# RetNet + S5 decoder layer on 8 cores: state layout in DRAM, S5 set-up, order and engine of loads and stores

**Profile.** How to read it: one execution, slowest core, us unless ns; L and a number is a source line. 1 busy time by engine, 2 the same in 40 slices (tenths; PEclk the granted TensorE clock), 3 DMA queues, 4 the chain that set the end, 5 groups by cost and what they waited for, 6 DMA issues and landing times.

```text
span 1261.9 us, 31735 instructions; the slowest of 8 cores (1244.0 to 1261.9 us)
## 1 busy us (share of the span) xinstructions
PE 1044.6 (83%) x12388; PEld 764.6 (61%) x12388; DVE 530.8 (42%) x1028; ACT 398.6 (32%) x878; POOL 249.7 (20%) x249
## 2 busy tenths in 40 slices
PE   0237699366988789999789998699999999999995
PEld 0113457244644677778578876397777777777762
DVE  2766845265657546564334331132223322222232
ACT  1205475265554333443234432031112222111110
POOL 1527523233423322332211130000000000000000
PEclk9968899688988889999899999899999999999997
DMA  9957469964953954433993379523111122121101
GB/s 180 203 87 150 95 143 161 139 181 103 198 150 84 155 146 141 127 101 99 189 226 116 119 146 201 124 68 111 59 60 60 62 90 69 61 76 60 59 27 42
DMA packets 135233, 147.25 MB, mean 117 GB/s; under 512 B 61080, under 2 KB 96408, under 8 KB 135088
## 3 DMA queue, kind: packets, MB, share of 16 engines
q1 hardware_dynamic: 101312, 99.62, 26.5%
q0 software_dynamic: 33776, 45.62, 24.1%
HBM read 152.29 MB, written 38.54 MB: 151 GB/s over the span
## 4 chain that ended last, share of the span: by engine, by line
PE 60%; DMA 13%; DVE 9%; issue 6%; POOL 5%; SPq 3%; ACT 2%; another core or an unknown queue 1%; DVEq 1%; POOLq 0%; ACTq 0%
PE PS L1015 17%; PE PS L1025 17%; PE PS L909 4%; PE PS L887 4%; DMA arena<-w_down 3%; DVE arena L1345 3%; POOL arena L1891 3%; DMA arena<-hTd 2%; SPq L2152 2%; PE PS L604 2%; DMA arena<-ysd 2%; PE PS L868 2%; PE PS L584 2%; PE PS L1039 1%; DMA ysd<-arena 1%
## 5 line engine op out<-in xcount | busy, mean ns | idle before, releaser
L1015 PEld LDWEIGHTS PS<-arena 128*128 128x128 bf16 x4352 | 244.2, 98 | 3.3
L1015 PE MATMUL PS<-arena 128*128 128x128 bf16 x4352 | 245.6, 219 | 0.0
L1025 PE MATMUL PS<-arena 128*128 128x512 bf16 x960 | 211.2, 381 | 0.0
L1025 PEld LDWEIGHTS PS<-arena 128*128 128x128 bf16 x960 | 93.8, 98 | 110.8 <-issue 1.9
L1845 DVE TENSOR_TENSOR arena<-PS,arena 128x1024 f32<-128x1024 f32 x17 | 20.8, 1224 | 226.9 <-PE PS L1025 185.7
L1309 ACT ACTIVATE arena<-PS 128x512 bf16<-128x512 f32 x136 | 77.8, 594 | 110.9 <-PE PS L1015 70.3
L1317 ACT ACTIVATE arena<-arena 128x1024 bf16<-128x1024 f32 x17 | 18.0, 1057 | 298.9 <-DVE arena L1848 298.9
L2064 POOL TENSOR_TENSOR arena<-arena 128x1 f32<-128x1 f32 x17 | 9.3, 549 | 497.2 <-DVE arena L1852 497.2
L1092 ACT ACTIVATE arena<-PS,arena 128x128 bf16<-128x128 bf16 x256 | 93.0, 476 | 30.4 <-PE PS L557 23.1
L1819 DVE TENSOR_TENSOR arena<-arena 128x512 bf16<-128x512 bf16 x136 | 56.3, 423 | 98.5 <-ACT arena L1309 97.6
L584 PE MATMUL PS<-arena 128*128 128x512 bf16 x272 | 72.0, 425 | 21.7 <-DMA arena<-w_in 11.5
(11 more groups left out here) (191 smaller groups left out, 1474.9 us busy)
## 6 DMA issues: line engine op xcount, KB each, us to landing
arena<-xin SPq DMA_DIRECT2D x34, 512.0 KB, 6.5
arena<-k_rot SPq DMA_DIRECT2D x17, 512.0 KB, 5.2
x1d<-arena SPq DMA_DIRECT2D x17, 512.0 KB, 3.5
arena<-x1d SPq DMA_DIRECT2D x17, 512.0 KB, 4.7
yout<-arena SPq DMA_DIRECT2D x17, 512.0 KB, 3.0
arena<-w_in POOLq DMA_DIRECT2D x4, 2048.0 KB, 28.8
arena<-w_ada POOLq DMA_DIRECT2D x8, 1024.0 KB, 13.6
arena<-w_up POOLq DMA_DIRECT2D x8, 1024.0 KB, 33.6
```

Source lines behind the costliest of these rows:

```text
L1015: ins = e.matmul(bank(2 + i % 4)[:, fi * 128:(fi + 1) * 128], lhsT=wup[k][:, f * 128:(f + 1) * 128], rhs=hT2[T % 2][:, k, :], start=k == 0 ...
L1025: ins = e.matmul(bank(6 + hf), lhsT=hid2[T % 2][:, f, :], rhs=wdn(f)[:, hf * 512:(hf + 1) * 512], start=i == 0, stop=i == 31)
```

**Starting point.**

| what | us |
|---|---|
| median of 3 runs (lowest, highest) | 1267.71 (1267.07, 1268.7) |
| the profiled execution, its own time | 1263.51 |
| its span, slowest core | 1261.9 |
| spans of the eight cores | 1244.0 to 1261.9 |
| PE busy | 1044.6 (83%) |
| DVE busy | 530.8 (42%) |
| ACT busy | 398.6 (32%) |
| POOL busy | 249.7 (20%) |

**Task.**

```python
def hybrid_layer(x, c, r0, s0_re, s0_im, pos0, ...):
    mod = einsum('bd,de->be', silu(c), w_ada) + b_ada
    sh1, sc1, gt1, sh2, sc2, gt2 = split(mod, 6)
    h = rms_norm(x, norm1_g) * (1 + sc1) + sh1
    q, k, v, g, u, gate_r, gate_s = split(einsum('bld,de->ble', h, w_in), IN_SPLITS)
    ret, r_new = retention(rotary(q), rotary(k) * 128 ** -0.5, v, r0)   # chunks of 128
    ret = rms_normalize(ret) * silu(g)
    ssm, s_re, s_im = s5(u, s0_re, s0_im, ...)     # 32 groups, 64 complex states each
    ssm = gelu(ssm); ssm = ssm * sigmoid(ssm @ w_glu)
    merged = sigmoid(gate_r) * (ret @ w_br) + sigmoid(gate_s) * (ssm @ w_bs)
    x = x + gt1 * (merged @ w_out)
    h2 = rms_norm(x, norm2_g) * (1 + sc2) + sh2
    return x + gt2 * (square(relu(h2 @ w_up)) @ w_down), r_new, s_re, s_im
# y = rms_norm(x, norm_f_g); the retention and S5 states are outputs too
```

**Patch.** The old retention states `sret` are stored by partition in DRAM (and `o_rets` written so), so that one partition's row is contiguous. The loads of the S5 constants stand first in SP's program, with a semaphore of their own; x, the rotary table and the mask of later tiles are issued after the weights of w_in have landed. The zeros of `kdd` are written at the start, and the DVE work on the S5 weights is placed otherwise. `Kb` has other memory; the U8 loads 0 and 1 stand at tile 5, the eight Toeplitz loads at tile 7, behind that tile's x and rotary table. ACT issues the stores of hT, retT and the gelu output right behind the work that makes them. No arithmetic is changed.

```diff
-    sret = din("sret", [16, 4, 128, 128])
+    sret = din("sret", [128, 16, 512])
-    o_rets = dout("o_rets", [16, 4, 128, 128])
+    o_rets = dout("o_rets", [16, 128, 512])
...
-        AR.at(tL_at)
+        AR.at(R_S5 + 8 * KB)
         Kb = AR.alloc([32, 128], BF16)
...
         def act_program(e):
-            e.wait_ge(d_s5p, 48)
+            e.wait_ge(d_s5c, 16)
             e.activation(out=tA[0], in_=ldt, func=AF.Exp).then_inc(t_exp, 1)
...
+            # store_hT, store_ret, store_yg: moved here from sp_program
             hT_1(0)
+            store_hT(0)
             for T in range(NT):
...
                     qkT_1(T - 1)
+                if T + 1 < NT:
+                    store_hT(T + 1)
...
                 uT_1(T)
+                if T >= 2:
+                    store_ret(T - 2)
...
                     gelu_S5(s_ended(T), 2)
+                    store_yg(s_ended(T))
...
         def dve_program(e):
-            e.wait_ge(d_cT, 32)
+            e.memset(Toep[0:16], 0.0).then_inc(t_tz, 1)
...
             input_factor()
+            e.wait_ge(d_kd, 16)
+            state_weights(0)
             front_ms(1)
             mod_A()
             front_xn(1)
-            state_weights(0)
+            state_weights(1)
             for T in range(NT):
...
                 if T == 0:
-                    state_weights(1)
+                    out_weights_re(0)
+                    out_weights_im(0)
...
-                if T in (1, 2):
-                    out_weights(T - 1)
+                if T == 1:
+                    out_weights_re(1)
+                if T == 2:
+                    out_weights_im(1)
...
-                if T == 2:
-                    e.wait_ge(t_wst, 4)
-                    e.memset(Toep, 0.0).then_inc(t_tz, 1)
...
             front_rs(0)
-            front_rs(1)
...
             for k in (2, 4):
                 rot_table(k)
+            front_rs(1)
...
-                    e.dma_start(out=R0b.rearrange("p b h e -> p (b h) e"), in_=sret.rearrange("b h d e -> d (b h) e")).then_inc(d_R0b, 16)
+                    e.dma_start(out=R0b.rearrange("p b h e -> p (b h e)"), in_=sret.rearrange("p b c -> p (b c)"), max_dma_last_dim=4096).then_inc(d_R0b, 16)
...
         def sp_program(e):
+            e.dma_start(out=s5c, in_=s5p).then_inc(d_s5c, 16)
             e.dma_start(out=cTf, in_=cT_in).then_inc(d_cT, 16)
             e.dma_start(out=cols, in_=cols_in).then_inc(d_cT, 16)
-            e.dma_start(out=s5c, in_=s5p).then_inc(d_s5p, 16)
             e.dma_start(out=ident, in_=k_ident).then_inc(d_ident, 16)
-            e.dma_start(out=dI[0:16], in_=dskip).then_inc(d_s5p, 16)
-            e.dma_start(out=seqp, in_=k_seqp).then_inc(d_s5p, 16)
...
             load_x(0)
             load_x(1)
             load_rot(0)
-            load_mask(0)
-            load_x(2)
-            load_rot(1)
+            e.wait_ge(t_tz, 1)
+            zero = ...
+            e.dma_start(out=kdd[:, :, 128:240], in_=zero).then_inc(d_kd, 16)
             e.wait_ge(m_mmA, 4)
             # the four loads of b_row
+            e.dma_start(out=dI[0:16], in_=dskip).then_inc(d_s5p, 16)
+            e.dma_start(out=seqp, in_=k_seqp).then_inc(d_s5p, 16)
+            e.wait_ge(d_wQK, 16)
+            load_x(2)
+            e.wait_ge(d_wVG, 16)
+            load_rot(1)
+            load_mask(0)
...
             def tables():
                 e.wait_ge(t_Kd, 8)
                 e.wait_ge(t_Ka, 8)
                 e.dma_start(out=kdd[:, :, 0:128], in_=Kb[0:16]).then_inc(d_kd, 16)
-                e.wait_ge(t_tz, 1)
-                zero = ...
-                e.dma_start(out=kdd[:, :, 128:240], in_=zero).then_inc(d_kd, 16)
+
+            def load_toep():
                 e.wait_ge(d_kd, 32)
-                e.wait_ge(t_CL, 2)
                 e.wait_ge(t_pool, N_POOL)
-                load_U8(0)
                 for a in range(8):
                     e.dma_start(out=Ttmp[a:128:8], in_=kdd[:, :, (7 - a) * 16:(7 - a) * 16 + 128]).then_inc(d_toep, 16)
-                load_U8(1)
...
             for T in range(NT):
...
+                if T == 0:
+                    e.wait_ge(d_wU, 16)
                 if T + 3 < NT + 2:
                     load_x(T + 3)
...
                 if T == 6:
                     tables()
-                for s, t in ((2, 10), (3, 12), (4, 15)):
+                if T == 7:
+                    load_toep()
+                for s, t in ((0, 5), (1, 5), (2, 10), (3, 12), (4, 15)):
                     if T == t:
                         load_U8(s)
```

More of the change, by code:

```diff
@@ L361, in build_program @@
         d_cT = sem("d_cT")
+        d_s5c = sem("d_s5c")
         d_s5p = sem("d_s5p")
@@ L1189, in front2_hT, with store_hT, store_ret, store_yg @@
                     front_hT(NT + T, b, A2, sh2, h2T)
+            def store_hT(T):
+                e.wait_ge(n_hT, T + 1)
+                e.dma_start(out=hTd[T], in_=hT2[T % 2].rearrange("p a b -> p (a b)")).then_inc(d_hTs[T % 2], 16)
+            def store_ret(T):
+                e.wait_ge(r_retT, T + 1)
+                e.dma_start(out=retd[T], in_=retT2[T % 2].rearrange("p a b -> p (a b)")).then_inc(d_rts[T % 2], 16)
+            def store_yg(s):
+                u, hf = s // 2, s % 2
+                e.wait_ge(s_gl, 2 * s + 2)
+                dst = ysd[u].rearrange("(q g) p n -> q p g n", q=2)
+                e.dma_start(out=dst[hf], in_=yg.rearrange("p h (g n) -> p (h g) n", g=8)).then_inc(d_yw, 16)
             front_sq(0)
@@ L1289, in act_program @@
                 if T == 0:
+                    store_ret(15)
+                if T == 1:
+                    store_ret(16)
+                if T == 0:
                     squares_1(16)
@@ L1296, in act_program @@
                     gelu_S5(s_ended(it), 6)
+                    store_yg(s_ended(it))
             front2_hT(15, 0)
@@ L1438, in state_weights, with out_weights_re, out_weights_im @@
                 tt_(o[1], t[0], t[1], ADD)
-            def out_weights(hf):
+            def out_weights_re(hf):
                 p, w, t = prods(hf, PWr, Cr, Ci)
-                o = [Cl[:, c, 8 * hf:8 * hf + 8].rearrange("p g l m -> p (g l m)") for c in range(2)]
                 tt_(t[0], w[0], p[0], MUL)
                 tt_(t[1], w[1], p[1], MUL)
-                tt_(o[0], tL[0], tL[1], SUB)
+                tt_(Cl[:, 0, 8 * hf:8 * hf + 8].rearrange("p g l m -> p (g l m)"), tL[0], tL[1], SUB)
+            def out_weights_im(hf):
+                p, w, t = prods(hf, PWr, Cr, Ci)
                 tt_(t[0], w[0], p[1], MUL)
                 tt_(t[1], w[1], p[0], MUL)
-                stt_(o[1], tL[0], -1.0, tL[1], MUL, SUB)
+                stt_(Cl[:, 1, 8 * hf:8 * hf + 8].rearrange("p g l m -> p (g l m)"), tL[0], -1.0, tL[1], MUL, SUB)
             def mod_A():
@@ L1669, in dve_program @@
             front_xn(1)
-            state_weights(0)
+            state_weights(1)
+            assert steps[0] == N_WALL, steps
             for T in range(NT):
@@ L1678, in dve_program @@
                 if T == 0:
-                    state_weights(1)
-                    assert steps[0] == N_WALL, steps
+                    out_weights_re(0)
+                    out_weights_im(0)
                 if s_ended(T) is not None:
@@ L1708, in dve_program @@
                     Rup_1(T - 1)
-                if T in (1, 2):
-                    out_weights(T - 1)
-                    assert steps[0] == N_CL - 12 + 6 * T, steps
+                if T == 1:
+                    out_weights_re(1)
+                if T == 2:
+                    out_weights_im(1)
+                    assert steps[0] == N_CL, steps
                 if 3 <= T <= 6:
-                    e.wait_ge(d_s5p, 48)
+                    e.wait_ge(d_s5p, 32)
+                    e.wait_ge(t_wst, 4)
                     for kq in (2 * T - 6, 2 * T - 5):
@@ L2093, in sp_program @@
             load_rot(0)
-            load_mask(0)
-            load_x(2)
-            load_rot(1)
+            e.wait_ge(t_tz, 1)
+            zero = Toep[0:16].rearrange("p g c -> p (g c)")[:, 0:32 * 112].rearrange("p (g c) -> p g c", g=32)
+            e.dma_start(out=kdd[:, :, 128:240], in_=zero).then_inc(d_kd, 16)
             e.wait_ge(m_mmA, 4)
@@ L2119, in load_U8 @@
                 else:
-                    e.wait_ge(d_kd, 32)
-                    e.wait_ge(t_CL, 2)
-                    e.wait_ge(t_pool, N_POOL)
+                    e.wait_ge(t_dve, N_CL)
                 src = uTd_[u].rearrange("(q g) p n -> q p g n", q=2)
                 e.dma_start(out=U8[hf].rearrange("p h g n -> p (h g) n"), in_=src[hf]).then_inc(d_U8[hf], 16)
[L2126 to L2130, removed]
             def load_ssm(u):
@@ L2143, in tables @@
                 e.dma_start(out=kdd[:, :, 0:128], in_=Kb[0:16]).then_inc(d_kd, 16)
-                e.wait_ge(t_tz, 1)
-                zero = Toep[0:16].rearrange("p g c -> p (g c)")[:, 0:32 * 112].rearrange("p (g c) -> p g c", g=32)
```

(25 more changed lines are left out.)

**Forecast.** The prediction took the first stage as bound twice by transfers rather than PE, at the start and around tile 7. Its terms, 20 + 7 + 4 + 2 - 3 = 30 us, gave 1238 us, with a range of 1220 to 1257.

**After the run.** The edit saved 0.84% of the run time.

| | before | after |
|---|---|---|
| median, us (lowest, highest; 4 runs each) | 1268.2 (1267.07, 1269.38) | 1258.1 (1256.49, 1258.68) |
| the profiled execution, its own time | 1263.51 | 1258.68 |
| its span, slowest core | 1261.9 | 1257.1 |
| PE busy in it | 1044.6 | 1062.6 |

The ratio is 0.9916, 95% interval [0.9886, 0.9945]. In some executions of these kernels the cores of a die run at a lower clock and take some per cent longer; ratios leave these out. The kernel is about 10 us faster; the forecast was 30, with 1257 as its upper end.

A forecast was written before the change was run, and what follows sets the result against it.

The forecast's parts named there:

- The two waits at tile 7 go away: First stage, around tile 7: u loaded earlier and x ahead of the Toeplitz loads remove both waits; 20 us taken.
- The long rows of the old states shorten the issue of the Toeplitz loads: First stage: less crowded queues shorten the issue, gain nearing 30 us; less contention for later state loads, 1 to 2 us.
- The start and the spread weights give 7 + 4 us: Start: earlier w_in and S5 set-up, 7 us; half the output weights spread over two tiles, large memset dropped, 4 us.
- the 6 us that w_in was to land earlier: Start: x, table and mask moved behind w_in let its last weights land about 6 us earlier.
- ACT's forty issues at 0.35 us cost 3 us: ACT's roughly forty store issues, about 0.35 us each and partly on the critical chain, cost 3 us.
- strongest way to the other side: ACT blocked by full queues at two transitions, Toeplitz loads still ending at 255: about 1275 us; chance of slower 0.05.
- The second stage and the MLP stay as they are: Second stage and MLP, taken as bound by PE, stay as they are.

**Why the prediction was wrong, and where it held.**

The measured outcome, 1268.2 to 1258.1 us (ratio 0.9916), is the sum of a gain near the forecast one and a loss that was forecast far too small. **The loss is the move of one store, that of the gelu output, from SP to ACT.** With that store alone given back to SP the changed kernel took 1248.05 us, ratio 0.978 [0.9748, 0.9811]; the changed kernel itself stands at 0.9916 and, on another chip, 0.9906. So the move costs 10 us by the times and 16 to 17 us by the ratios, and the rest of the change is worth about 28 us, where the forecast for it (30, with 3 us for ACT's stores in it) was 33. The traces give 10 to 11 us: from tile 12 to 13 it takes 28 us in the changed kernel and 22 to 23 with that store on SP, and from the last u of the first stage to the second product of the S5 gate in the second stage 52 and 46 to 48.

- *The two waits at tile 7 go away (20 us forecast).* Right in the mechanism, too large in the price. The 21.2 us of PE for u and the 9.1 us of ACT for x are gone, the copies of the Toeplitz matrix start 22 us earlier, and from tile 7 to tile 8 it takes 19 us, not 36. But with the order of these loads alone put back, the kernel had a ratio of 0.9993 [0.9981, 1.0005] to the kernel before, so the order is worth 10 to 11 us at the end: tile 8 came 15 us later and the last u of the first stage 12.
- *The long rows of the old states shorten the issue of the Toeplitz loads (a share of those 20 us, and 1 to 2 us later).* Not borne out. The issue did fall, from 28.8 to 19.0 us, but with the old layout in the changed kernel it was 13.2 us on the slowest core and at most 21.4 us on any, and the ratio was 0.9934 [0.9909, 0.9958], within the intervals. With the old order of the loads it was 16 to 19 us. What shortened the issue stays open. The long rows did shorten the way from the first issue to the last landing, from 27 to 31 us to 19 to 25, but the loads then also started later.
- *The start and the spread weights give 7 + 4 us.* Borne out as far as the traces show it. On the four cores of the changed kernel that had no stretch at a granted clock of 0.81, tile 7 came 9 to 13 us earlier (219 to 208 on core 0). GpSimd sends the weights behind the last of w_in at 87 us where it sent them at 90 (medians over the cores), so the 6 us that w_in was to land earlier were 3. The parts were not tried alone.
- *A stretch at a granted clock of 0.81, in no term.* Where the stretch at 0.81 occurs, tiles 4 to 7 take 57 us instead of 51, and the median over the cores was 5 us. It was seen in 4 of 8 cores and in 8 of 8 in the two traces of the changed kernel, in none in the trace of the kernel before. That trace is no fair sample: a core with the stretch has a mean clock of 0.916 to 0.936 in the traces, one without it 0.934 to 0.951, and of the kernel before 93 of 184 cores lay below 0.933 over the executions that the ratios rest on, of the changed kernel 61 of 88. By this sign the stretch comes in both kernels, and cores below that mark took 6 to 8 us longer in either. It does not explain the loss, as the run with all stores on SP had it in every core and took 1249.97 us.
- *A wait at the start, in no term.* A new wait at the start was missed: the store of the zeros into `kdd`, 112 KB in packets of 224 bytes, took 35.7 us beside the weight loads, and DVE's work on the S5 weights waited for it until 41.4 us. DVE stood still for only 1.9 to 3.3 us of that, as it had other work until then. It was not tried alone.
- *ACT's forty issues at 0.35 us cost 3 us.* This is the step that failed. It priced the issues by their usual length; measured, the term is 10 to 17 us. The ordinary issues cost nothing that shows: with hT and retT on ACT and the gelu store on SP the time was as good as with all on SP (1248.05 and 1249.97 us). The gelu store costs in two ways. It fills ACT's queue with about 2,048 packets of 128 bytes, so that the next small store, of hT near 314 us or of retT near 414 us, holds ACT for 9.7 and 11.7 us. The first of these holds costs 5 to 6 us between tiles 12 and 13; the second is not in the slowest core's chain of waits. And its wait no longer orders SP's program, so the next load of u on SP, also of 128-byte packets, drains beside it while GpSimd's weights of the second stage are loading, three queues at once: the store lands in 28.2 to 33.3 us, and in 21.3 to 26.3 with the store on SP. That this load is what slows the landing is argued from the counts of packets below; no run moved that load alone. Moved alone into the kernel before, where it does not hold ACT, the store still cost a ratio of 1.0055 [1.0014, 1.0096]. The prediction named ACT being held in full queues at two transitions as its strongest way to the other side, took SP's 28.8 us as the pattern, and then gave a slower kernel 0.05.
- *The second stage and the MLP stay as they are.* Wrong for the second stage. Seven us were given back at its second tile, where PE waits for the gelu output to go to DRAM and back, and 3 more by its end. Giving the gelu store back to SP shortens the way from the last u to the second product of the S5 gate from 52 to 48 us; in the kernel before it was 45. The 3 us by the end of the stage did not come back with it and stay open. The MLP did take the same time: from the last product of the S5 gate to the end of the span about 535 us in both (medians over the cores).
- *The terms as a sum.* The order of the loads (10 to 11 us) and the start (some 10 us) do not add up to the 28 us that the change is worth without the move of the gelu store. The order was tried only with that store on ACT, and the rest of the 28 us is not split.

The Trainium skill, page "DMA: Bandwidth & Descriptors", section "Queues, rings and completion order", says that a DMA engine takes the queues with work in turn and switches at packet boundaries; the trace agrees, with 885, 888 and 886 packets of three queues in 12 us at sizes of 2 KB, 128 and 128 bytes. The Trainium skill, page "Trainium Kernel Development and Optimization", section "Key Constraints", adds that issuing from several engines at once only saves the sequencer's issue time. No run here shows even that saved: with all stores on SP the ratio to the kernel before was 0.9806, with hT and retT on ACT 0.978 [0.9748, 0.9811], and with the gelu store on ACT too 0.9916 and 0.9906.

**What to carry to other kernels.**

Before a store moves to another engine, price it by packets, not by bytes or by its own issue: count its packets, ask what drains at the time, and look at which instruction stands next in that queue, as that one pays. A hold is cheapest on the engine whose next work is not urgent. And a wait in an issue program is also an order: taking it away lets later transfers run beside, not behind, the one that the chain needs.

**What the runs showed of the hardware.**

- Queues share the DMA engines by packet and not by byte: 885 of 1.78 MB, 888 of 0.11 MB and 886 of 0.11 MB in 12 us. With a third busy queue of small packets each queue had 74 turns per us, with two 86 (one window each).
- Behind a store of about 2,048 packets of 128 bytes that met weight loads, the next DMA issue of the same engine took 8.6 to 12.2 us on ACT and 11 to 17 us on SP, where it is 0.3 to 0.4 us otherwise. The store's own issue took 0.38 us.
- Such a store landed in 3.0 us at its fastest and in 28.2 to 33.3 us beside the weights and a third queue.
- The granted clock had stretches of 120 to 145 us at 0.81, between its levels of 1.2 and 2.4 GHz, in the first stage of some cores (4 and 8 of 8 in two traces of the changed kernel, 2 of 8 in that of the kernel before with only the gelu store moved), and not in the MLP from 900 to 1200 us, where every core of every trace had 0.99 or 1.00.
